# Orders of gates, level exponentials and normed rows, and scores ahead of the value product, in a two-layer hybrid trunk

**Profiler page.** One profiled execution on the slowest core, in us unless ns is written; L12 is line 12 of the kernel. 1 busy time (PEld: TensorE's weight loads), 2 busy tenths in 40 slices (PEclk: granted clock), 3 DMA queues, 4 the chain that ended last, 5 costly groups with the idle time before them and its releaser, 6 DMA issues.

```text
span 1789.6 us, 30305 instructions
## 1 busy us (share of the span) xinstructions
PE 1486.1 (83%) x11834; PEld 1159.4 (65%) x11834; DVE 717.4 (40%) x1730; ACT 576.5 (32%) x1031; POOL 343.1 (19%) x235
## 2 busy tenths in 40 slices
PE   3999876978998599988579998669799975999782
PEld 3878875876786455555358798669678664555450
DVE  5137979024452511111252299770354424111114
ACT  5234544245522111111143355333554221111112
POOL 5201240220210022222132023213003000222210
PEclk8989986989999699999879899789899996999996
DMA  6111230112160989999642022301114338999994
GB/s 223 48 48 61 88 138 9 66 48 72 49 229 26 359 335 386 390 395 392 239 161 95 11 85 83 109 20 61 52 66 142 129 122 337 385 380 391 396 393 177
DMA packets 91990, 321.95 MB, mean 180 GB/s; under 512 B 15376, under 2 KB 15760, under 8 KB 75232
## 3 DMA queue, kind: packets, MB, share of 16 engines
q1 hardware_dynamic: 75376, 289.46, 43.0%
q0 software_dynamic: 10240, 17.33, 2.9%
q10 hardware_dynamic: 6256, 13.51, 2.0%
HBM read 302.49 MB, written 34.01 MB: 188 GB/s over the span
## 4 chain that ended last, share of the span: by engine, by line
PE 54%; SPq 18%; DVE 13%; issue 8%; DMA 3%; ACT 3%; POOL 1%; ACTq 0%; DVEq 0%; POOLq 0%
PE ps L736 15%; PE ps L759 14%; SPq L554 10%; SPq L560 6%; PE ps L1028 4%; PE ps L746 3%; PE ps L969 3%; PE ps L1049 2%; PE ps L949 2%; PE ps L727 1%; DVE sc L1368 1%; DMA r<-w_expert_up 1%; PE ps L942 1%; PE ps L1017 1%; PE ps L802 1%
## 5 line engine op out<-in xcount | busy, mean ns | idle before, releaser
L759 PE MATMUL ps<-x_high,chunk_high_a 128*128 128x264 f32 x896 | 267.8, 299 | 16.4 <-POOL gate_up_low L2077 11.6
L759 PE MATMUL ps<-x_low,chunk_high_a 128*128 128x264 f32 x896 | 263.6, 294 | 0.0
L759 PE MATMUL ps<-x_high,gate_up_low 128*128 128x264 f32 x896 | 263.4, 294 | 0.0
L2077 POOL TENSOR_TENSOR gate_up_low<-gu_ring,chunk_high_a 128x1024 fp32r<-128x1024 f32 x56 | 135.3, 2428 | 495.0 <-ACT chunk_high_a L1741 495.0
L759 PEld LDWEIGHTS ps<-x_high,chunk_high_a 128*128 128x128 f32 x896 | 178.6, 199 | 21.0 <-issue 20.7
L759 PEld LDWEIGHTS ps<-x_low,chunk_high_a 128*128 128x128 f32 x896 | 178.7, 199 | 0.0
L759 PEld LDWEIGHTS ps<-x_high,gate_up_low 128*128 128x128 f32 x896 | 178.2, 199 | 0.0
L1647 DVE COPY r<-ps 128x512 f32<-128x512 f32 x64 | 44.2, 691 | 303.4 <-PE ps L1017 303.4
L2128 POOL DMA_INDIRECT r<-xrow,idx x64 | 61.3, 957 | 496.0 <-PE ps L1017 258.2
L736 PE MATMUL ps<-gate_up_low,x_high 128*128 128x512 f32 (+1 forms) x352 | 145.2, 413 | 0.0
L2003 ACT ACTIVATE r<-ps 128x256 f32<-128x256 f32 x64 | 24.5, 383 | 308.3 <-PE ps L1028 308.3
(11 more groups left out here) (337 smaller groups left out, 3028.4 us busy)
## 6 DMA issues: line engine op xcount, KB each, us to landing
gu_ring<-w_in SPq DMA_DIRECT2D x20, 2048.0 KB, 9.2
r<-w_expert_down SPq DMA_DIRECT2D x44, 512.0 KB, 20.2
gu_ring<-w_expert_gate SPq DMA_DIRECT2D x20, 1024.0 KB, 19.4
gu_ring<-w_expert_up SPq DMA_DIRECT2D x20, 1024.0 KB, 23.7
dn_ring<-w_expert_down SPq DMA_DIRECT2D x40, 512.0 KB, 18.6
expert<-w_expert_gate SPq DMA_DIRECT2D x12, 1024.0 KB, 17.9
expert<-w_expert_up SPq DMA_DIRECT2D x12, 1024.0 KB, 22.9
expert<-w_expert_down SPq DMA_DIRECT2D x24, 512.0 KB, 19.2
```

Source lines behind the costliest of these rows:

```text
L759: last = mm(o[:, lo:hi], w[:, c, quarter(name, j)], x[:, c, lo:hi], start=c == 0 and k == 0, stop=c == KC - 1 and k == 2)
L2077: G.tensor_tensor(low[:, :, cols], w[:, :, cols], high[:, :, cols].bitcast(F32), ALU.subtract).then_inc(sem["low_p"], 1)
```

**Old kernel.**

| what | before |
|---|---|
| time, median of 3 runs | 1787.55 us (1785.26 to 1790.28) |
| the profiled execution, its own time | 1791.53 us |
| its span | 1789.6 us |
| TensorE busy (PE) | 1486.1 us, 83% |
| VectorE busy (DVE) | 717.4 us, 40% |
| ScalarE busy (ACT) | 576.5 us, 32% |
| GpSimd busy (POOL) | 343.1 us, 19% |
| mean granted TensorE clock | 0.898 |
| chain that ended last | PE 54%, DMA issue queue (SPq) 18%, DVE 13%, issue 8% |

**Reference program.**

```python
for layer in range(2):
    xn = rmsnorm(h, mix_norm_g[layer])
    hq, hf, hi, hg, aq, ak, av, iq, ik, iw, gate_a, gate_b = split(xn @ w_in[layer])
    y_a = hgrn2_mixer(hq, hf, hi, hg, ...)       # 4 heads of 128, decays exp(b_t - b_s)
    y_b = dsa_mixer(aq, ak, av, iq, ik, iw, ...) # 132 keys per query, softmax, 8 heads, 2 kv heads
    merged = sigmoid(gate_a) * (y_a @ w_branch_hgrn) + sigmoid(gate_b) * (y_b @ w_branch_dsa)
    h = h + merged @ w_out[layer]
    h = h + hier_moe(rmsnorm(h, ffn_norm_g[layer]), router weights, 32 experts of width 256)
return rmsnorm(h, final_norm_g)[:, 16:]
```

**Change tried.**

- The late log gate of ScalarE (`log_gates(3)`) stands behind the last query row and the weight part that follows it, no longer ahead of them.
- ScalarE's first two level exponentials stand behind gate output 6, no longer behind gate output 7.
- The two widest levels of each pair of heads are taken over by ScalarE instead of VectorE.
- In the output stage TensorE has one order of jobs, with the transposes one product later and the router products later still, and VectorE has another (`norm_order`), in which it norms tiles ahead of the routers' logits. ScalarE's part is rewritten to match.
- In the attention, for the first five groups, the scores of the group two ahead stand between a group's transposes and its value product; before, they stood behind the value product. The later groups are as before.

```diff
--- before.py
+++ after.py
@@ -78,6 +78,7 @@
               **{("wo1", q): ("wb", 7) for q in range(4)}}
 GATES = [("ga", c) for c in range(8)] + [("gb", c) for c in (4, 5, 6, 7, 0, 1, 2, 3)]
 SLOT3 = 12
+AHEAD = 6
 LEVELS = 8
 HP = HH // 2
 STEPS = HP * (LEVELS - 1)
@@ -115,18 +116,16 @@
 
 def output_order():
 
-    done = []
-    for half, i in [(0, 0), (0, 1), (0, 2), (0, 3), (1, 0), (1, 1), (1, 2), (1, 3), (0, 4), (1, 4)]:
-        yield ("wo", half, i)
-        if half == 0 and i < 4:
-            continue
-        done.append((half, i))
-        k = len(done) - 2
-        if k >= 1:
-            yield ("ro", k - 1)
-        if k >= 0:
-            yield ("xt2", k)
-    yield ("ro", NT - 1)
+    w, x, r = (lambda half, i: ("wo", half, i)), (lambda i: ("xt2", i)), (lambda i: ("ro", i))
+    yield from [w(0, 0), w(0, 1), w(0, 2), w(0, 3), w(1, 0), w(1, 1), w(1, 2), x(0), w(1, 3), r(0), x(1),
+                w(0, 4), r(1), x(2), w(1, 4), r(2), x(3), r(3), x(4), r(4)]
+
+
+def norm_order():
+
+    w, x, r = (lambda half, i: ("wo", half, i)), (lambda i: ("xt2", i)), (lambda i: ("ro", i))
+    yield from [w(0, 0), w(0, 1), w(0, 2), w(0, 3), w(1, 0), w(1, 1), x(0), w(1, 2), x(1), w(1, 3), x(2),
+                r(0), w(0, 4), x(3), r(1), w(1, 4), x(4), r(2), r(3), r(4)]
 
 
 def plan_jobs():
@@ -164,11 +163,16 @@
     groups = [(i, g) for i in range(NT) for g in range(2)]
     add(*[("qk", 0, h) for h in range(4)])
     for n, (i, g) in enumerate(groups):
-        if n + 1 < len(groups):
+        if n == 0:
+            add(*[("qk", 0, 4 + r) for r in range(4)])
+        elif AHEAD <= n < len(groups) - 1:
             ni, ng = groups[n + 1]
             add(*[("qk", ni, 4 * ng + r) for r in range(4)])
         add(FILL[n])
         add(*[("pt", i, g, k) for k in range(i + 1)])
+        if n + 1 < AHEAD:
+            ni, ng = groups[n + 2]
+            add(*[("qk", ni, 4 * ng + r) for r in range(4)])
         add(("pv", i, g))
     add(*FILL[len(groups):])
     for c, key in (("ga0", ("ga", 3)), ("ga1", ("ga", 7)), ("gb0", ("gb", 3)), ("gb1", ("gb", 7)), ("hi", ("hi", NT - 1)), ("hg", ("hg", 3)), ("wa", ("wa", 7))):
@@ -929,7 +933,7 @@
                 groups = [(i, g) for i in range(NT) for g in range(2)]
                 kts = 0
                 for n_, (i, g) in enumerate(groups):
-                    if n_ + 1 < len(groups):
+                    if n_ == 0 or AHEAD <= n_ < len(groups) - 1:
                         scores(*groups[n_ + 1])
                     fill(n_)
                     n = TS[i]
@@ -941,6 +945,8 @@
                             hd = 4 * g + (0, 2, 1, 3)[r]
                             last = tr(s[0:TS[k], r * n:(r + 1) * n], pb[0:n, hd, T0[k]:T0[k] + TS[k]], ident[0:n, 0:n])
                         last.then_inc(sem["pe_done"], 1)
+                    if n_ + 1 < AHEAD:
+                        scores(*groups[n_ + 2])
                     s = take(("pv", i, g))
                     for k in range(i + 1):
                         freed(("pt", i, g, k))
@@ -1337,14 +1343,8 @@
                     if first_tile(l) == 0:
                         V.copy_predicated(AT[0:n, hs, 0, 0:n], bc(lvm[0:n, l, 0:n], 1, 2),
                                           s[0:n, 2 * P:2 * P + 2 * n].rearrange("p (h t) -> p h t", h=2))
-                    if l < INNER:
-                        last = V.copy_predicated(diag[:, hs, :, :].rearrange("p h j t -> p (h j) t"), bc(lvm[:, l, :], 1, 2 * (NT - 1)),
+                    last = V.copy_predicated(diag[:, hs, :, :].rearrange("p h j t -> p (h j) t"), bc(lvm[:, l, :], 1, 2 * (NT - 1)),
                                                  s[:, 0:2 * P].rearrange("p (j t) -> p j t", t=BLK))
-                    else:
-                        half = 2 ** (l - 1)
-                        for r in range(0, P, 2 * half):
-                            last = V.tensor_copy(AT[r:r + half, hs, 1:, r + half:r + 2 * half],
-                                                 s[r:r + half, 0:2 * (NT - 1) * half].rearrange("p (h j t) -> p h j t", h=2, t=half))
                     last.then_inc(*free(("lv", p, l)))
 
                 for i in range(1, NT):
@@ -1392,7 +1392,8 @@
                         differences(m + 2)
                     if b_ > 0 and m + 1 < STEPS:
                         products(m + 1)
-                    take_level(a_, b_)
+                    if b_ < INNER:
+                        take_level(a_, b_)
                 for i in range(1, NT):
                     after(prev[i])
                     s_ = sc[0:TS[i], i, 4:4 + W[i]]
@@ -1528,7 +1529,7 @@
                     done(("ro", i))
                     tt(lg[0:TS[i], i, :], job_slab(("ro", i))[0:TS[i], 0:36], rb[0:TS[i], :], ALU.add).then_inc(*free(("ro", i)))
 
-                for job in output_order():
+                for job in norm_order():
                     i = job[-1]
                     if job[0] == "wo":
                         n, half = TS[i], job[1]
@@ -1871,23 +1872,35 @@
                         log_gates(2)
                     if j == 2:
                         key_rows(2)
-                        log_gates(3)
+                log_gates(3)
+
+                def level_exp(m):
+                    act.wait_ge(*at("d_ready", m + 1))
+                    e = decay[:, m % 4, :, T0[first_tile(m % 7 + 1)]:]
+                    A(e, e, ACT.Exp).then_inc(sem["ex_ready"], 1)
+
                 for n in range(8):
                     gate_out(n)
                     if n == 0:
                         key_rows(3)
-
-                def level_exp(m):
-                    act.wait_ge(*at("d_ready", m + 1))
-                    e = decay[:, m % 4, :, T0[first_tile(m % 7 + 1)]:]
-                    A(e, e, ACT.Exp).then_inc(sem["ex_ready"], 1)
-
-                level_exp(0)
-                level_exp(1)
+                    if n == 6:
+                        level_exp(0)
+                        level_exp(1)
+
+                def take_wide(p, l):
+                    done(("lv", p, l))
+                    s, half, hs = job_slab(("lv", p, l)), 2 ** (l - 1), slice(2 * p, 2 * p + 2)
+                    for r in range(0, P, 2 * half):
+                        last = A(AT[r:r + half, hs, 1:, r + half:r + 2 * half],
+                                 s[r:r + half, 0:2 * (NT - 1) * half].rearrange("p (h j t) -> p h j t", h=2, t=half), ACT.Copy)
+                    last.then_inc(*free(("lv", p, l)))
+
                 for _, a_, b_ in level_order():
                     m = a_ * 7 + b_ - 1
                     if b_ > 0 and m + 2 < STEPS:
                         level_exp(m + 2)
+                    if b_ >= INNER:
+                        take_wide(a_, b_)
                 for p in range(HP):
                     hs = slice(2 * p, 2 * p + 2)
                     act.wait_ge(*at("d_ready", STEPS + p + 1))
@@ -1978,18 +1991,27 @@
                 for q in range(4):
                     high_part("wo1", q)
                 load_scale("ffn_norm_g")
-                for job in output_order():
-                    i = job[-1]
-                    if job[0] == "wo" and (job[1] == 1):
-                        freed(("wo", 0, i))
-                        freed(("wo", 1, i))
-                        row_rms(i)
-                    elif job[0] == "xt2":
-                        act.wait_ge(*at("xn_ready", NT + i + 1))
-                        act.dma_start(xrow[T0[i]:T0[i] + TS[i], :], xn[0:TS[i], i % 2, :]).then_inc(sem[f"xw{i % 2}"], 16)
-                        done(("xt2", i))
-                        A(xnT[:, :, T0[i]:T0[i] + TS[i]], job_slab(("xt2", i)).rearrange("p (c t) -> p c t", c=KC)[:, :, 0:TS[i]],
-                          ACT.Copy).then_inc(*free(("xt2", i)))
+                def norm_rms(i):
+                    freed(("wo", 0, i))
+                    freed(("wo", 1, i))
+                    row_rms(i)
+
+                def store_rows(i):
+                    act.wait_ge(*at("xn_ready", NT + i + 1))
+                    act.dma_start(xrow[T0[i]:T0[i] + TS[i], :], xn[0:TS[i], i % 2, :]).then_inc(sem[f"xw{i % 2}"], 16)
+
+                def take_rows(i):
+                    done(("xt2", i))
+                    A(xnT[:, :, T0[i]:T0[i] + TS[i]], job_slab(("xt2", i)).rearrange("p (c t) -> p c t", c=KC)[:, :, 0:TS[i]],
+                      ACT.Copy).then_inc(*free(("xt2", i)))
+
+                norm_rms(0)
+                norm_rms(1)
+                for i in range(NT):
+                    store_rows(i)
+                    if i + 2 < NT:
+                        norm_rms(i + 2)
+                    take_rows(i)
                 act.wait_ge(*at("rt_ready", 1))
                 A(ge, ge, ACT.Exp).then_inc(sem["rt_exp"], 1)
                 act.wait_ge(*at("rt_ready", 2))
```

**Predicted.** Up to the experts a chain hopping between engines, with TensorE often idle, then expert loads were taken to bound the time. Terms of 8, 3, 4 plus 1.5, and 3 us became about 18 per layer, 36 in all: 1751 us, range 1738 to 1768.

**After the run.** Faster: a run takes 1.6% less time than it did.

The changed kernel took 1762.56 us (median of 4 runs, 1761.23 to 1764.70) against 1788.91 us for the kernel before beside it: 26.35 us less, a ratio of 0.9842 with a 95% interval of 0.981 to 0.9874 (the ratio is that of the record; the quotient of the two medians is 0.9853). The forecast was 1751 us, with a range of 1738 to 1768 us.

What follows compares the result with a forecast made beforehand.

Steps and rivals of the forecast that it cites:

- a shorter front: Part up to the experts, both layers: expert loads start when it frees their buffers, so shortening it moves the whole stage forward.
- The first term: Output stage's normed rows: most TensorE waits ahead of transposes go, last two rows return about 1.1 us; 8 us per layer.
- The third term: Start of the levels: table load and two exponentials run under gate 7, 4 us per layer; wide copies to ScalarE, 1.5 us.
- The wide copies: In the levels: copies of about 0.4 and 0.7 us leave VectorE's chain for ScalarE, which has room; 1.5 us per layer.
- The second term: Gates: last query row and gate 3's weights come before the late log gate; 3 us per layer, next key row still blocking.
- The fourth term: Attention: scores fill waits ahead of the value product, about 1 us left in each of four groups; 3 us per layer.
- The forecast's way to a slower kernel: Attention: if VectorE ran behind, ten swaps each wait for a four-head softmax pass, giving about 1813 us; slower overall: 0.03.

**Why the prediction was right in direction and ten microseconds too hopeful.**

The main cause of the measured outcome: four reorderings took waits of TensorE and VectorE out of a chain on which they stood in full, in both layers. The stages that they touch became 26.4 us shorter together (gates 4.8, levels 7.0, attention 6.7, output 7.8 us), and the time fell by 26.35 us, from 1788.91 to 1762.56 us. Undone one at a time, the output orders cost 6.7 us, the attention's order 7.2 us, the log gate's place 8.2 us and the early exponentials 5.3 us, each within a few us. No single part carries the gain.

That a shorter front moves the whole expert stage was right but for a small part. It takes 25.4 us from the last router product to the first expert product in both kernels, and then, to the last down product, 255.0 us before and 255.3 us after in layer 0, and 250.2 and 252.7 us in layer 1, though its loads keep the transfer engines 94 to 96% busy.

The first term failed. It said that VectorE's norms would no longer wait for router products, so that the output stage loses 8 us per layer, with only 1.1 us of copy wait put back for each of the last two tiles. The waits ahead of the transposes did go, and up to the last output product the stage became 13.3 us shorter in layer 0, of which 2.9 us are a router product and transposes that moved behind it. But the tail behind it grew from 9.8 to 19.2 us, so the stage lost only 3.9 us. Two things were missed. ScalarE copies the transposed rows of tile 2 only after the root mean square of tile 4, which needs the last output product: a wait of 3.26 us ahead of a router product whose rows had stood transposed for over 5 us. And the new order leaves three router products and two transposes behind the last output product, where two and one stood before. In that tail the granted clock is 0.53 and the router products take 2.92, 3.63 and 3.63 us, where the two before took 1.71 and 3.65 us. With that copy alone put ahead of the root mean square, the kernel took 1752.28 us, 10.3 us less than the changed one, and the output stage 101.7 us in place of 107.2 and 107.0 us. That is 9.5 and 9.2 us per layer less than before the change, more than the 8 us forecast. So the size of the term was within reach. The part of the term that failed is the end: put at about 1.1 us of copy wait for the last two rows, the tail grew by 9.4 us, 6.5 us beyond the work that moved into it. ScalarE's order, which the diff shows, was not read through.

The third term was half right. To run the first two level exponentials under the last of the early gate products was put at 4 us: the start came 4.5 us earlier (it had waited for a table load and the first exponential, not for both), but the same reordering made a weight part of GpSimd meet one of VectorE's differences, which took 2.42 us in place of 0.69 us, and with the exponentials late again the levels grew by 3.0 us, not 4.5 us. The wide copies were put at 1.5 us, their full length in VectorE's chain (the two lengths that the forecast named, 0.4 and 0.7 us, make 1.1 us; a third piece of 0.34 us stands in the same chain at 276.58 us and makes it 1.44 us): with them back on VectorE the levels grew by 0.57 us, since VectorE otherwise waits 0.93 us for TensorE at that place. A length on the chain is not the gain of taking it off when another engine is nearly as late.

The second term, that the gates' products wait less once the last query row and its weights no longer stand behind ScalarE's late log gate, was right in mechanism and a little large: 2.1 and 2.7 us against 3 us per layer. The next key row still blocks ScalarE, as forecast, for 3.2 us. With the log gate back in its place alone, the longest wait ahead of a gate was 5.3 us again and the stage 2.6 and 2.2 us longer.

The fourth term, that scores moved ahead of the value product fill its wait, was right in size: 3.4 us per layer against 3 us. The wait that is left was put at about 1 us in each of four groups, and it is 4.0 us per layer; but that is in part luck, for it stands elsewhere. One or two of the four scores run in the wait; the next one waits 0.55 or 1.44 us until ScalarE, after a table load of 1.28 us and a sigmoid of 0.61 us, has emptied the gate's accumulator. The forecast put it at the fourth score and at the transposes' copy. The forecast's way to a slower kernel, a wait for a softmax pass of four heads at each of the ten places where scores moved ahead, did not open: no such wait appeared.

Summed: the forecast's terms were 8, 3, 5.5 and 3 us per layer, 19.5 us, which it took as 18 without a reason; the stages gave 3.9, 2.4, 3.5 and 3.4 us, 13.2 us. The 9.6 us that are missing in both layers together are the output tail (8.2 us), the levels (4 us) and the gates (1.2 us), less 0.8 us that the attention gave beyond its forecast and 3 us that the rounding had already taken off. That the time still fell within the range of 1738 to 1768 us owes something to that rounding and to the width of the range.

**What to carry to other kernels.**

When the orders of several engines are moved against each other, read each engine's program through for the last items, not only for the steady state: one copy left behind a step that needs the last product cost 10.3 us here. Price a step taken off an engine by the idle time that opens in its place, and look at what the earlier start runs into. To judge a change of half a per cent that has several parts, compare stage lengths in the traces: of the four stages that the change touches, most repeated within half a microsecond where an edit left them alone, while the totals of one kernel spread over several us.

**What the runs showed of the hardware that was not expected.**

A stage that no edit touches changed its length by up to 6.6 us between profiles. The index stage of layer 1 took 111.3 us before and 105.0 us after; over the six experiments it was 111.4, 110.6, 105.0, 104.8, 107.7 and 109.9 us. Its length goes with the granted clock, as the busy times by window of the kernels before and after show:

```profile
977.00:1026.00 49.00, 48.20 (x310) 35.75 (x311) 15.59 (x38) 16.42 (x41) 0.00 (x0) 0.83 0.13 44
```

```profile
960.00:1003.00 43.00, 42.18 (x311) 31.41 (x312) 15.46 (x37) 16.46 (x40) 0.00 (x0) 0.96 0.14 50
```

The same 310 or so products take 6 us more at 0.83 than at 0.96. Nothing here shows what sets the clock in that stage. The spans of the two profiles differ by 28.8 us: 26.4 us from the four stages and 9.8 us from the index stages, less 4.5 us in the stretches between levels and attention and 3.0 us from the first expert products on. That this comes near the 26.35 us of the medians is a balance of such swings.

In the output tail of the kernel after the granted clock fell from 1.00 to 0.53 after a wait of 3.26 us, and, with ScalarE's copy ahead of the root mean square, to 0.52 after one of 1.1 us, behind router products of 36 columns and transposes. It stayed low for the rest of the tail, in which TensorE was busy for 13.66 of 15.90 us in the kernel after and for 8.70 of 9.90 us with the copy ahead.
